# The same program with its on-chip tiles at other addresses: every streamed and weight tile at a multiple of 512 bytes

**Trace summary.** One profiled execution on the slowest core, in us unless ns is written; L12 is line 12 of the kernel. 1 busy time (PEld: TensorE's weight loads), 2 busy tenths in 40 slices (PEclk: granted clock), 3 DMA queues, 4 the chain that ended last, 5 costly groups with the idle time before them and its releaser, 6 DMA issues.

```text
span 2391.2 us, 37523 instructions
## 1 busy us (share of the span) xinstructions
PE 2255.1 (94%) x10570; PEld 1819.6 (76%) x10571; DVE 1742.3 (73%) x2124; ACT 1293.0 (54%) x1736; POOL 794.3 (33%) x784
## 2 busy tenths in 40 slices
PE   6899997888976999999999999999999999999997
PEld 2679876776764788888878888878888887878886
DVE  1684423577765799976689866687999768689697
ACT  2332212675324677755567655566777556576575
POOL 2153003792234233432223222232333322233242
PEclk9899998899987999999999999999999999999999
DMA  7134205882235899987689967697999868799695
GB/s 245 61 128 146 59 17 131 249 224 78 106 115 200 288 370 372 372 290 232 215 283 373 361 216 231 224 321 241 368 378 361 302 215 276 261 330 371 230 352 176
DMA packets 299220, 583.98 MB, mean 244 GB/s; under 512 B 23889, under 2 KB 53601, under 8 KB 297057
## 3 DMA queue, kind: packets, MB, share of 16 engines
q1 hardware_dynamic: 269248, 501.68, 60.2%
q0 software_dynamic: 26560, 69.06, 10.6%
q10 hardware_dynamic: 3362, 12.59, 1.4%
HBM read 544.79 MB, written 44.24 MB: 246 GB/s over the span
## 4 chain that ended last, share of the span: by engine, by line
PE 62%; DVE 4%; issue 2%; DVEq 1%; DMA 0%; ACT 0%; ACTq 0%; POOL 0%; POOLq 0%
PE psum L2036 55%; DVE d_wlo L1863 3%; PE psum L2018 3%; PE psum L1976 2%; PE psum L1986 2%; DVE d_up L1876 0%; DMA d_xg<-xn_d,d_entry 0%; DVE d_act L1882 0%; DMA d_entry<-list_d 0%; DVE d_atlo L1888 0%; DVEq L1542 0%; DVE d_y_two L1853 0%; DVEq L1541 0%; ACT d_y_two L1764 0%; DVEq L1540 0%
## 5 line engine op out<-in xcount | busy, mean ns | idle before, releaser
L1863 DVE TENSOR_TENSOR d_wlo<-d_raw,d_whi 128x1024 fp32r<-128x1024 f32 x578 | 673.8, 1218 | 81.5 <-ACT d_whi L1739 79.9
L1739 ACT ACTIVATE d_whi<-d_raw 128x1024 fp32r<-128x1024 f32 x578 | 574.6, 1053 | 117.8 <-PE psum L2036 86.0
L2036 PE MATMUL psum<-d_whi,d_xthi 128*128 128x512 f32 x1152 | 458.7, 398 | 0.1
L2036 PE MATMUL psum<-d_whi,d_xtlo 128*128 128x512 f32 x1152 | 454.6, 395 | 0.0
L2036 PE MATMUL psum<-d_wlo,d_xthi 128*128 128x512 f32 x1152 | 454.5, 394 | 0.0
L1863 DVE TENSOR_TENSOR d_wlo<-slab,d_whi 128x1024 fp32r<-128x1024 f32 x292 | 343.5, 1218 | 15.4 <-ACT d_whi L1739 13.6
L1642 POOL DMA_INDIRECT out_dram<-d_yst,d_dest x49 | 93.3, 1905 | 781.5 <-DVE d_yst L1910 724.8
L1739 ACT ACTIVATE d_whi<-slab 128x1024 fp32r<-128x1024 f32 x292 | 292.5, 1054 | 6.0 <-PE psum L2036 5.6
L2036 PEld LDWEIGHTS psum<-d_whi,d_xtlo 128*128 128x128 f32 x1152 | 217.0, 188 | 50.7
L2036 PEld LDWEIGHTS psum<-d_whi,d_xthi 128*128 128x128 f32 x1152 | 217.0, 188 | 50.0 <-issue 1.6
L2036 PEld LDWEIGHTS psum<-d_wlo,d_xthi 128*128 128x128 f32 x1152 | 217.2, 189 | 48.3
(11 more groups left out here) (322 smaller groups left out, 3984.4 us busy)
## 6 DMA issues: line engine op xcount, KB each, us to landing
slab<-in_w_gate_up_dram SPq DMA_DIRECT2D x144, 1024.0 KB
d_raw<-in_w_gate_up_dram SPq DMA_DIRECT2D x144, 1024.0 KB, 9.0
d_raw<-in_w_down_dram SPq DMA_DIRECT2D x144, 1024.0 KB, 7.1
b_wp<-in_w_ada_dram POOLq DMA_DIRECT2D x16, 1024.0 KB, 7.7
slab<-in_w_in_dram SPq DMA_DIRECT2D x12, 1024.0 KB, 5.5
slab<-in_w_ada_dram SPq DMA_DIRECT2D x8, 1024.0 KB
a_xin<-in_x_dram ACTq DMA_DIRECT2D x2, 2048.0 KB
v_d<-a_vst POOLq DMA_DIRECT2D x16, 256.0 KB, 2.7
```

The source lines that it names most:

```text
L1739: nc.scalar.activation(whi[n % NW][:, part, :], raw[n % NRAW][:, part, :], ACT.Copy).then_inc(whi_ok, 1)
L1863: nc.vector.tensor_tensor(wlo[n % NW][:, part, :], raw[n % NRAW][:, part, :], whi[n % NW][:, part, :].bitcast(F32), ALU.subtract).then_inc ...
L2036: mm = nc.tensor.matmul(to, m_[:, KH * h + k, :], w_[n % NW][:, k, :], start=(h == 0 and k == 0 and q == 0), stop=(h == 1 and k == KH - 1 ...
```

**Old kernel.**

| | us |
|---|---|
| three runs | 2384.26, 2389.17, 2391.97 (median 2389.17) |
| the profiled execution | 2392.84 |
| its span | 2391.2 |
| PE busy | 2255.1 (94%) |
| DVE busy | 1742.3 (73%) |
| ACT busy | 1293.0 (54%) |
| bytes moved | 583.98 MB, mean 244 GB/s |

**Task.**

```
mod = silu(c) @ w_ada + b_ada                       -> shift, scale, gate, twice
h = rms_norm(x) * (1 + sc1) + sh1
q, k, v, f, gb, gc, u = split(h @ w_in)             8 heads of 64; 512 channels of conv
attn = forgetting_attention(norm(q), norm(k), v, log_sigmoid(f))
conv = gb * causal_conv3(gc * u)
x = x + g1 * (concat(norm(attn), norm(conv)) @ w_out)
h2 = rms_norm(x) * (1 + sc2) + sh2
top 4 of 32 experts per token; per expert: gu = h2 @ w_gate_up[e] (1024 x 2048),
    act = swiglu(gu), y = act @ w_down[e] (1024 x 1024); x = x + g2 * sum of weighted y
```

**Change tried.** No compute instruction of any loop changes, none moves to another engine or another place. What changes is the order and place of allocations, and with it addresses. `ones_row` (a row of ones) is now the first row of `ones_all`; its memset goes. `cnw` and `fold` move ahead of `slab`, and a dummy tile of 128 bytes after them fills up to a multiple of 512. In `expert_block` seven kinds of small tiles go behind the large ones, and `pick` ahead of `rowe`.

```diff
+PAD = 128
@@ shared
-    s.ones_row = sb("ones_row", [1, P], F32)
     s.ones_all = sb("ones_all", [P, P], F32)
+    s.ones_row = s.ones_all[0:1, :]
@@ project_block, GpSimd
-                own.link(nc.gpsimd.memset(s.ones_row[:, :], 1.0))
@@ expert_block
         xg = [sb(f"d_xg{b}", [P, D], F32) for b in range(2)]
-        entry = [sb(f"d_entry{b}", [ROWS[b], 3], I32) for b in range(2)]
-        roww = [sb(f"d_roww{b}", [ROWS[b], 1], F32) for b in range(2)]
-        rowt = ...; dest = ...; dest_next = ...; two = ...; spare = ...
         xthi, xtlo, athi, atlo = (sb("d_" + n, [P, KT, P], F32R) for n in ("xthi", "xtlo", "athi", "atlo"))
...
         bhl = sb("d_bhl", [P, 2 * F + D], F32R)
+        pick = sb("d_pick", [P, P], F32R)
         rowe = sb("d_rowe", [P, P], F32)
         rowi = sb("d_rowi", [P, P], I32)
+        entry = ...; roww = ...; rowt = ...; dest = ...; dest_next = ...; two = ...; spare = ...
         colf, coli = sb("d_colf", [P, E], F32), sb("d_coli", [P, E], I32)
-        pick = sb("d_pick", [P, P], F32R)
@@ build
+        s.cnw = s.sb("cnw", [P, s.CT], F32)
+        s.fold = s.sb("fold", [P, s.HD], F32)
+        s.sb("to_512_bytes", [P, PAD // 4], F32)
         s.slab = s.sb("slab", [P, s.KT, s.HALF], F32)
         with ExitStack() as mixer:
             s.convn = s.sb("convn", [P, s.CT, s.T], F32, mixer)
             s.early = [s.sb(f"early{i}", [P, 2, s.T], F32R, mixer) for i in range(2)]
             s.crs = s.sb("crs", [P, 2, s.HALF], F32, mixer)
-            s.cnw = s.sb("cnw", [P, s.CT], F32, mixer)
-            s.fold = s.sb("fold", [P, s.HD], F32, mixer)
```

More of the change, by code:

```diff
@@ L1494, in expert_block @@
         bhl = sb("d_bhl", [P, 2 * F + D], F32R)
+        pick = sb("d_pick", [P, P], F32R)
         rowe = sb("d_rowe", [P, P], F32)
         rowi = sb("d_rowi", [P, P], I32)
+        entry = [sb(f"d_entry{b}", [ROWS[b], 3], I32) for b in range(2)]
+        roww = [sb(f"d_roww{b}", [ROWS[b], 1], F32) for b in range(2)]
+        rowt = [sb(f"d_rowt{b}", [ROWS[b], 1], F32) for b in range(2)]
+        dest = [sb(f"d_dest{b}", [ROWS[b], 1], I32) for b in range(2)]
+        dest_next = [sb(f"d_dest_next{b}", [ROWS[b], 1], I32) for b in range(2)]
+        two = sb("d_two", [1, 1], I32)
+        spare = sb("d_spare", [P, 1], F32)
         colf, coli = sb("d_colf", [P, E], F32), sb("d_coli", [P, E], I32)
-        pick = sb("d_pick", [P, P], F32R)
         turned_x = psum[:, 6:8, :].rearrange("p a (k n) -> p (a k) n", n=P)
```

**Forecast.** PE's pace was taken to bound the experts; two-block groups 16.2, one-block groups 11.9, projection 2.9 and mixer 1.5 sum to 32.5 us off the median 2389.2, giving 2357; own range 2346 to 2370, 8 in 10 2328 to 2384.

**Outcome.** Run time went down by 1.3%.

| | before | after |
|---|---|---|
| median of five runs, us | 2389.17 | 2358.86 |
| lowest and highest | 2384.26, 2391.97 | 2354.82, 2360.92 |
| the profiled execution, and its span | 2392.84, 2391.2 | 2360.78, 2359.2 |

The ratio is 0.987 (95% interval 0.9859 to 0.9881), 30.3 us less. The forecast was 2357. What follows shows that the number came out for a reason that is only partly the one I gave.

The account below looks back on a forecast made before the run.

Parts of the forecast that it names:

- PE's pace: Products of 512 columns: 226.7 ns each, 5.6 less in the experts, 6.6 less in odd slabs and the mixer.
- Two-block groups: Experts, 12 groups of 252 products: 1.41 us less for each of eleven, 0.7 for the first, sum 16.2 us.
- One-block groups: Experts, 24 groups: 13 x 0.58, 4 x 0.85 and 7 x 0.15 us less, sum 11.9.
- floor of DVE: One-block groups: DVE's splits hold the period at 36.0 us, not the 35.75 that PE alone would give.
- gaps before the second transposes: One-block groups, sign of a right forecast: PE idles there in all of them, groups of one run 36.0 us apart.
- the projection: Before the experts: odd slabs gain 3.2 us, the odd `v` slab loses 0.3, sum 2.9 us less.
- The attention: Counted at nothing: it mostly reads multiples of 128 already, and PE waits for ACT and DVE there.
- The mixer: Eight token tiles of 48 products, 2.5 us less, counted as 1.5 because PE also waits for DVE.
- Rival 1: More than 128 bytes of alignment counts: PE's pace goes to 215 ns, time 2312 us; chance 0.12, whole or half.
- Rival 2: No change: address does not matter or DVE gives the gain back; 2389 us, or 2385; chance 0.12.
- Rival 3: DMA becomes the bound of one-block groups, held at 36.6 us: 10.9 us lost, time 2368; chance 0.06.
- Rival 4: Slower: operands at the same place in memory get in each other's way, pace about 240 ns, 2442 us; chance 0.05.

Follow-up runs that it names:

- experiment 3's second kernel: Changed kernel with only the experts' weight tiles (whi, wlo) moved to 96 past 512, stationary tiles at 0: 2392.4 us, ratio to before 1.0014.
- The grid: A kernel of its own, PE alone, streaming 24 float32r products per pair of operand places: mean 227.9 ns at distance 0 modulo 256, 233.3 at most others.
- the kernel at 96: Changed kernel with the dummy tile at 224 instead of 128 bytes, so tiles at 0 past 512 lie at 96: 2363.45 us, ratio 0.9888.
- the kernel with one pad: Kernel before plus one 128-byte dummy tile ahead of xthi, putting the experts' stationary tiles at 96 like the weight tiles: 2364.11 us, ratio 0.9897.
- experiment 8: Changed kernel without the product lo*hi of the last k of each half for the 128-row block, for its time alone: 2331.75 us, one execution.
- experiment 1: Own kernel, PE alone, float32r products at 11 x 11 operand places (256 columns at 5 x 5): 512 columns mean 227.9 ns at distance 0 modulo 256.
- experiment 2: Own kernel of 1 MB loads per start address, compute engines idle, then splits: 33.3 to 33.5 us at 0 and 256, 34.9 to 35.8 at 32, 64, 96, 128.

**Why the prediction was right, and where it was not.**

*PE's pace: size right, rule wrong.* I took 226.7 ns from the even slab and wrote that its operands are "multiples of 128" where the odd slab's stationary one is "not a multiple of 64". The number came out because the change puts all operands at one place, and the even slab's were at one place too (384 and 384). That is luck: the same rule gave 2351 us for experiment 3's second kernel, which took 2392.4. The grid, the kernel at 96 and the kernel with one pad show the rule to be the distance. The experts' mean fell from 232.35 to 227.32, so 5.0 and not 5.6 ns: the ten or so products after each batch of transposes still take 224 to 236 ns.

*Two-block groups.* 1.28 us each for 1.41, and 0.78 for the first one (forecast 0.7): 14.8 for 16.2, with the pace's 5.0 for 5.6 ns.

*One-block groups.* The sum is nearly right, 12.7 for 11.9, its parts are not. (With 150 products for 152, PE's 0.85 would have been 0.84.) I took the earlier trace rows's period of 36.01 for a floor of DVE. Its first instructions in the kernel after:

```profile
807.97 0.29 DVE L1916 TENSOR_SCALAR d_pick<-d_rowe,d_colf 128x128 fp32r<-128x128 f32 x1 [3.14 <-issue]
...
843.79 0.29 DVE L1916 TENSOR_SCALAR d_pick<-d_rowe,d_colf 128x128 fp32r<-128x128 f32 x1 [1.44 <-issue]
...
879.71 0.63 DVE L1916 TENSOR_SCALAR d_pick<-d_rowe,d_colf 128x128 fp32r<-128x128 f32 x1 [1.49 <-issue]
```

The period in the same group is 35.82, with splits as long as before; the wait ahead of the second `d_pick` fell from 1.64 to 1.44, which is all of the difference. In the groups behind it the period goes down to 35.2 with fewer products (experiment 8). So it held a part that depends on PE, within what the trace calls issue. PE bounds these groups before and after: the 17 that follow a one-block group gain 0.58 to 0.71 us, 0.67 on average, where I had 0.85 for the four of the same expert and 0.58 for the 13 others. Of the signs named, gaps before the second transposes did not come. DVE's waits for ACT in four groups fell from 4.2 us to

```profile
DVE d_wlo L1863 <- ACT d_whi L1739: 2.7, 4, 0.7
```

and not to nothing. Of the seven groups after a two-block one six gained 0.13 to 0.16, as forecast (0.15), and the first 0.35.

*Before the experts: 5.1 us for 4.4, by luck.* Read from first and last products of each part: the projection ends 0.6 us sooner where I had 2.9. Four odd slabs gained 0.57 to 0.63 each and the first one 0.14, the odd `v` slab lost 0.32 as forecast, but the even `v` slab lost 1.09 (0.6 to 1.1 in the ten kernels with these places), which I had not costed. The attention, costed at nothing, takes 168.9 us for 173.0; in the ten kernels with its tiles at one place 168.4 to 170.7, with the addresses of before 173.0 and 172.4. The gain lies in the first two heads, where the kernel before waits for a load (3.4 us) and for DVE's `b_ptlo` (2.3); after, the second wait is 0.2, and 3.1 us of issue stand in the place of the first. The mixer took 147.3 for 146.4, no gain for the forecast 1.5: its tiles wait for DVE's `c_an`, 7.6 us in all where it was 6.3. From the mixer's last product to the first transposes of the experts it is 1.3 less. The first expert group starts at 737.3, but at 739.0 in the same kernel taken again, so some 2 us of these parts are chance. With 14.8 and 12.7 in the experts the parts make 32.6; behind the last product the kernel after takes 0.6 longer, which leaves the 32.0 between the two spans. The medians are 30.3 apart, so the forecast, made from the sum of 32.5, is 2 us too low.

*The rivals.* Rival 1 (alignment beyond 128 bytes counts) is excluded, the pace is 226.7 at 0, 96 and 256. Rival 2: excluded by the time. Rival 3 (DMA bounds one-block groups): not at 35.9 nor at the 35.2 of experiment 8, where two groups were held by the gather of `d_xg` and none of the others by a load. Rival 4 had the mechanism the wrong way round: operands that meet at the same place are the fast case, and I had the price of the opposite in the trace.

*What stays open.* Why a shared place within 256 bytes is faster, and why +64 helps and -64 does not; what orders the cells with 256 columns; why the even `v` slab got slower; whether the attention's gain is PE's pace or the timing of its loads; the rule for places that are no multiple of 32, where the grid's two times differ in some cells by up to 7 ns.

**What to carry over.**

Where two float32r operands of 512 columns stream at 232 to 234 ns, compare their addresses modulo 256 with each other before aligning anything: one pad of 128 bytes was worth 1%, and the same tiles aligned on one side alone were worth nothing. When two rows differ in an address, list every relation between the addresses (each alone, and their difference) and keep the ones that the rows can't separate as rivals; my three rows of 512 columns all fitted the difference, and I didn't write it down. And a period of an engine that seems free of waits is a floor only once a run with less work elsewhere leaves it as it is.

**What the runs showed of the hardware.**

Float32r products of 512 columns, operands at multiples of 32: 227.9 ns on average with moving and stationary operand at a distance of 0 modulo 256, 229.4 at +64, 233.3 at any other; of 256 columns, 119.4 to 119.8 at distance 0, and 114.2 in two of three cells at -64 (experiment 1). Loads with runs of 2048 bytes: 376 to 378 GB/s into starts at multiples of 256, 352 to 360 at 32, 64, 96 or 128 (experiment 2). Copies on ACT (1057 or 1058 ns) and subtractions on DVE (1225 or 1226 ns) of 128x1024 take the same at all seven combinations of places.
